# Scoring the past K pages: one whole-page product and one sum over heads, in place of eight multiply-and-sum operations

### What is the reference?

```python
k_past = cache_k[l][page_table].reshape(DB, past_len, A_HEADS, A_DH)   # DB = 8, past_len = 1024
...
gate = jnp.einsum('bqhd,bhnd->bhqn', qf, kmean)       # kmean: mean of K over a block of 256 positions
_, sel = lax.top_k(gate, n_sel)
s_sel = jnp.einsum('bqhd,bhqsjd->bhqsj', qf, ks) * scale      # scores of q against each past K row
...
gates = jax.nn.sigmoid((h @ lw['w_gate'] + lw['b_gate']).astype(jnp.float32))
merged = (g_a * (oa.reshape(B, S, A_W) @ lw['w_br_moba']) + g_r * (...) + g_m * (...))
```

### What was edited?

The eight operations of a page, each of which multiplies 128 columns and sums them to one score, become one product of all 1024 columns, written over the page, and one sum over the last axis of an 8 x 128 view. The sum of page g is issued behind the product of page g + 1 (the last page's behind its own product), and a new semaphore, key_prod, holds it until its product is done. The slot is counted as used by the sum. The values computed are the same.

```diff
-    kq_ready = sem("kq_ready")
+    kq_ready, key_prod = sem("kq_ready"), sem("key_prod")
...
+    def dve_page_sum(dve, i, c, g):
+
+        s = g % 4
+        dve.wait_ge(key_prod, i * 2 * NPAGES + (c * NPAGES + g + 1))
+        nc.vector.tensor_reduce(Sb[:, c, g, :], kvA[:, s, :].rearrange("p (h e) -> p h e", h=A_HEADS),
+                                AX.X, ALU.add).then_inc(kv_used[s], 1)
+
     def dve_page(dve, i, c, g):
...
         dve.wait_ge(page_full[s], i * 64 + 16 * (2 * c + g // 4 + 1))
-        for h in range(A_HEADS):
-            k = kvA[:, s, h * P:(h + 1) * P]
-            last = nc.vector.tensor_tensor_reduce(k, k, qBA[:, c, h * P:(h + 1) * P], 1.0, 0.0,
-                                                  ALU.mult, ALU.add, Sb[:, c, g, h:h + 1])
-        last.then_inc(kv_used[s], 1)
+        nc.vector.tensor_tensor(kvA[:, s, :], kvA[:, s, :], qBA[:, c, :], ALU.mult).then_inc(key_prod, 1)
+        if g:
+            dve_page_sum(dve, i, c, g - 1)
         if g == NPAGES - 1:
+            dve_page_sum(dve, i, c, g)
             dve.wait_ge(kv_used[s], i * 4 + (n0 + 2 * c + 2))
             nc.vector.tensor_copy(DA["S"][:, bass.ds(i * 2 + c, 1), :, :], Sb[:, c:c + 1, :, :]
                                   ).then_inc(s_in_place, 1)
```

### What does the profiler show before the change?

One profiled execution on the slowest core, in us unless ns is written; L12 is line 12 of the kernel. 1 busy time (PEld: TensorE's weight loads), 2 busy tenths in 40 slices (PEclk: granted clock), 3 DMA queues, 4 the chain that ended last, 5 costly groups with the idle time before them and its releaser, 6 DMA issues.

```text
span 3130.7 us, 53717 instructions
## 1 busy us (share of the span) xinstructions
PE 2860.2 (91%) x22379; PEld 2822.4 (90%) x22379; DVE 1660.8 (53%) x2848; ACT 1058.9 (34%) x895; POOL 27.4 (1%) x52
## 2 busy tenths in 40 slices
PE   7999999999999959879558769989999999999998
PEld 7999999999999948779538759989999999999998
DVE  4445554545565443442229877765555555545454
ACT  5333333333443322312133322223343333333344
POOL 0000000000000000000010000000000000000000
PEclk9999999999999976978779978889999999999999
DMA  7565555555566627474439857755655555555553
GB/s 219 176 234 180 182 182 181 181 182 181 160 219 186 190 68 265 130 279 152 98 103 360 307 206 263 267 183 173 204 174 175 184 179 187 176 184 179 186 160 99
DMA packets 500309, 594.26 MB, mean 190 GB/s; under 512 B 12184, under 2 KB 471192, under 8 KB 499376
## 3 DMA queue, kind: packets, MB, share of 16 engines
q1 hardware_dynamic: 485136, 559.13, 54.7%
q0 software_dynamic: 4912, 19.35, 2.2%
q10 hardware_dynamic: 10112, 13.70, 1.2%
HBM read 569.82 MB, written 22.32 MB: 189 GB/s over the span
## 4 chain that ended last, share of the span: by engine, by line
PE 35%; DVE 9%; DMA 2%; issue 2%; ACT 2%; DVEq 0%; POOL 0%; SPq 0%; ACTq 0%; POOLq 0%
PE PS L547 11%; PE PS L548 11%; PE PS L549 11%; DVE kvA L1583 3%; DVE splitL L504 3%; DVE pvSum L1611 2%; DMA scratch_t<-t5row 1%; PE PS L665 1%; ACT splitH L498 1%; DMA kvA<-cache_k 1%; DVE PS L1551 0%; DMA xT<-scratch_x 0%; PE PS L356 0%; ACT EV L1542 0%; PE PS L604 0%
## 5 line engine op out<-in xcount | busy, mean ns | idle before, releaser
L504 DVE TENSOR_TENSOR splitL<-raw,splitH 128x2048 fp32r<-128x2048 f32 x464 | 1011.7, 2180 | 841.8 <-ACT splitH L498 822.4
L498 ACT ACTIVATE splitH<-raw 128x2048 fp32r<-128x2048 f32 x464 | 846.2, 1829 | 1602.8 <-PE PS L549 1571.5
L547 PE MATMUL PS<-hH,splitH 128*128 128x264 f32 x4608 | 1327.3, 288 | 32.1 <-DVE splitL L504 20.4
L548 PE MATMUL PS<-hL,splitH 128*128 128x264 f32 x4608 | 1319.5, 286 | 0.0
L549 PE MATMUL PS<-hH,splitL 128*128 128x264 f32 x4608 | 1318.5, 286 | 0.0
L547 PEld LDWEIGHTS PS<-hH,splitH 128*128 128x128 f32 x4608 | 882.7, 192 | 38.3 <-DVE splitL L504 25.0
L548 PEld LDWEIGHTS PS<-hL,splitH 128*128 128x128 f32 x4608 | 882.7, 192 | 0.1
L549 PEld LDWEIGHTS PS<-hH,splitL 128*128 128x128 f32 x4608 | 877.7, 190 | 0.0
L547 PE MATMUL PS<-hidH,splitH 128*128 128x264 f32 x1408 | 402.0, 286 | 0.6 <-DVE splitL L504 0.5
L548 PE MATMUL PS<-hidL,splitH 128*128 128x264 f32 x1408 | 399.4, 284 | 0.0
L549 PE MATMUL PS<-hidH,splitL 128*128 128x264 f32 x1408 | 399.1, 283 | 0.0
(11 more groups left out here) (321 smaller groups left out, 2241.6 us busy)
## 6 DMA issues: line engine op xcount, KB each, us to landing
raw<-ffn_w SPq DMA_DIRECT2D x240, 1024.0 KB, 5.1
raw<-w_in SPq DMA_DIRECT2D x64, 1024.0 KB, 5.7
raw<-w_gate SPq DMA_DIRECT2D x48, 1024.0 KB, 5.5
kvA<-cache_k SPq DMA_DIRECT2D x64, 512.0 KB, 6.7
kvA<-cache_v SPq DMA_DIRECT2D x64, 512.0 KB, 6.1
raw<-ffn_w SPq DMA_DIRECT2D x32, 768.0 KB, 4.7
raw<-w_mem_kv SPq DMA_DIRECT2D x16, 1024.0 KB, 5.8
raw<-w_out SPq DMA_DIRECT2D x16, 1024.0 KB, 5.7
```

The costliest lines, as they stand in the source:

```text
L498: nc.scalar.activation(splitH[:, s, tiles, :], raw[:, u, 0:nk, :], ACT.Copy).then_inc(hi_ready, 1)
L504: nc.vector.tensor_tensor(splitL[:, s, tiles, :], raw[:, u, 0:nk, :], splitH[:, s, tiles, :].bitcast(F32), ALU.subtract).then_inc(split_re ...
L547: nc.tensor.matmul(out, w_hi, H[:, k, 0:n], start=first, stop=False)
L548: nc.tensor.matmul(out, w_hi, L[:, k, 0:n], start=False, stop=False)
```

### How fast was the old version?

| what | value |
|---|---|
| median of three runs | 3130.26 us |
| profiled execution, its own time | 3132.59 us |
| its span | 3130.7 us |
| PE busy | 2860.2 us (91%) |
| DVE busy | 1660.8 us (53%) |
| ACT busy | 1058.9 us (34%) |
| K scoring, first to last start | 1643.2 to 1829.5 us |
| chain that ended last, DVE kvA L1583 | 3% of the span |

### What did the forecast say?

VectorE was taken to bound the kernel while the 64 K pages are scored. Two passes adding 33 us, less 11 us of vanished gaps, gave 22 us more: 3152 us, with a range of 3138 to 3168 us.

### Faster or slower?

Change in run time: +0.9%.

The changed kernel takes 3159.11 us (median of 4 runs, 3156.31 to 3160.66); the kernel before takes 3131.0 us in its 4 runs of the same comparison. The ratio is 1.009, with a 95% interval of 1.0073 to 1.0108: 28 us slower.

A forecast was written before the change was run, and what follows sets the result against it.

The forecast's parts named there:

- a second pass that costs more than it saves: On VectorE in the page scoring, two passes over the columns cost more than seven starts save: about 33 us for 64 pages.
- the price of a page: On VectorE, a page's product and sum take 2.25 us where the old page took 1.74 us, 0.51 us more.
- the lengths of the sum and of the old page: On VectorE, a sum over 1024 columns takes 1.16 us, and the old page's eight operations 1.74 us.
- The overlap of neighbours: Consecutive VectorE operations overlap by some 70 ns, which was used to put a new page at 2.25 us.
- The give-back: VectorE's two "issue" gaps before its splits, 11.9 us, vanish or shrink much with 32 page operations a body: 11 us less.
- the later release of the slots: Page loads: a slot comes free about one product later, but DMA engines get more time per page, so no new wait.
- The way to the other side: 9.7 us of VectorE's waits for ScalarE absorbed, sum about 1.0 us: about 3130 us; chance of the same time 0.04.

### Why was the prediction right?

Forecast was 3152 us, between 3138 and 3168, and slower; measured was 3159.11 us. The direction was right, and so were the two large terms of the sum, a second pass that costs more than it saves and gaps that close. A change of 22 us was forecast and 28 us came: the price of a page was some 3 us too low, and the waits for pages, put at nothing, were 3.4 us.

- **The main cause: a second pass over the page costs more than the saved starts.** VectorE bounds the stretch in which the 64 K pages are scored, and there a page of 1024 columns went from eight fused multiply-and-sums, one starting every 0.213 us (1.70 us a page), to a product and a sum that start 1.13 us apart (2.27 us a page). VectorE's busy time in the stretch rose by 36.25 us and the kernel's time by 28. With half the columns left out of each sum, at the same number of operations, the sum fell from 1210 to 678 ns, 1.04 ns for a column, and the kernel from 3159.11 to 3135.55 us. In both forms a column costs this (fused operations of 128 and 256 columns in the kernel before last 288 and 421 ns); the old form pays 128 x 1.04 = 133 ns and some 80 ns for start and accumulator read, eight times; the new one pays 1024 x 1.04 = 1065 ns and some 70 ns, twice. So 0.64 us of fixed cost became 0.14, and 1.07 us of columns became 2.13. In the Trainium skill, "VectorE: DVE Perf Modes", "The perf-mode tier table", a sum along the columns has a rate of 1x only, and so has a product of two fp32 tensors. At the 0.96 GHz of the same page's "Specifications" one column in a cycle would take 1.04 ns, an estimate from the page; the trace agrees, with 1.04 ns.
- **The step that was mis-sized: the lengths of the sum and of the old page.** The new page was put at 2.25 us and the passes at 33 us more; VectorE's work rose by 36.25 us. The sum was put at 1.16 us, by the 0.98 ns a column between sums of 128 and 256 columns; it lasted 1.21 us, at 1.04 ns a column. The overlap of neighbours, put at 70 ns, was near 80, so that the page came to 2.27 us. The old page was put at 1.74 us, the busy time of its group over 64 pages, while its starts are 1.70 us apart: that busy time counts the tail of the last operation of a pair of pages, during which VectorE already runs the next instruction.
- **The give-back was right.** The two gaps of 6 us before a body's first split were expected to go, 11 us; they went from 11.9 to 0.5 us. They are the loop's jump back in a long body. With the old form of the scoring and VectorE's loop written out as straight code the kernel took 3118.67 against 3129.41 us, the gaps were gone and the same VectorE work passed in 175.3 us in place of 186.7. The changed kernel had nothing left to gain that way (3157.66 us written out). Set against each other without jumps, the two forms are 39 us apart: that is the true price of the change, of which the shorter loop body hid 11. The queue that brings in instructions moved 17 packets in the stretch before and 3 after. In the Trainium skill, "Runtime: NRT & Kernel Launch", "Instruction fetch mechanics", a taken branch to a target outside what the engine holds must fetch it before the engine goes on; the gaps before (11.9 us) and the straight code (none before a split) agree. The changed kernel jumps back as often, with a shorter body. It isn't the load on the DMA engines that closes the gaps: with half of each sum left out these were 0.91 busy in the stretch, 0.94 in the kernel before, and the gaps were still 0.5 us.
- **A step that was left out of the sum: the later release of the slots.** The prediction said that it brings no new wait, as the DMA engines get more time for a page. Each slot is counted as used one product later, and the waits for pages rose from 0.8 to 4.2 us. This is the step that failed. With every sum put behind its own product they were gone, but each sum then started 0.11 us later, and the kernel took 3162.22 us. It stayed cheap because VectorE had become slower: put alone into the kernel before it cost 15.1 us (3144.51 us), with 10.3 us of waits for pages, and with half of each sum left out of the changed kernel, which brought a page to about 1.73 us, these waits were 13.3 us.
- **The sum after the fact.** 36.25 us of VectorE work, 3.4 us more waits for pages, 11.4 us fewer gaps: 28.2 us, against 28.1 measured in the stretch. The terms that were missed did not cancel: they add up to the 6 us that the forecast was short. The way to the other side that was named, an overlap that makes the sum cost 1.0 us and absorbed waits for ScalarE, did not come: those waits were 9.7 us before and 9.6 after, as they lie ahead of the first page.

### What carries over to other kernels?

Before fused operations are replaced by a pass for each step over the whole tile, compare the fixed cost saved with the columns added: here an operation's fixed cost was some 70 to 80 ns and a column 1.04 ns, so a second pass over 1024 columns costs what 13 to 15 starts cost, and only six were saved, from eight to two. Look at idle time with "issue" at the top of a loop body: a long body can pay several microseconds at each jump, and writing out the loop, or fewer instructions, takes that back without touching the arithmetic. A change that moves the release of a buffer should be priced at the speed that the consumer will have after it.

### What did the runs show of the hardware that was not expected?

- A body that runs through hundreds of short VectorE operations cost 6 us at each jump back, and the DMA engines sank with it: written out, the stretch moved 356 GB/s where it had moved 334.
- One dependent wait between two VectorE operations of 1024 columns costs 0.11 us (starts 1.25 us apart for 1.14), less than half of the 0.24 us that the idle time and the lost overlap at a small copy had suggested. The Trainium skill, "VectorE: DVE Perf Modes", "The DRAIN you can't avoid", has an example of eight copies in which a semaphore after each costs nothing. Here a sum that waits for the product just ahead of it does cost something, 0.11 us, and for this case the measurement decides.
- With four slots, a release later by less than one page (the seventh of the next page's eight operations) cost 15.1 us when VectorE took a page in 1.70 us. In the traces the scoring stretch grew by 12.1 us: 9.5 us more waits for pages (10.3 for 0.8), 2.1 us of "issue" before accumulator reads, whose cause stays open, and 0.9 us more busy time, less some tenths elsewhere. The spans of the two traces differ by 13.2 us; the rest of the 15.1 us, the difference of the medians, lies between executions.
